# Seven of the first eight top-k units run in the residual stage, and each attention tile's first scores issue before the previous tile ends

### Which function is being tuned?

```
x  = x + gate1 * (merged @ w_out)               # residual stage
h2 = rmsnorm(x) * (1 + scale2) + shift2
q  = (h2 @ w_pq).reshape(tokens, 8 heads, 2 halves, 128)        # PEER
s  = einsum(q, sub_keys)                        # 128 key scores per half
sv, si = top_k(s, 16)                           # per half
cs, ci = top_k(sv[0][:, None] + sv[1][None, :], 16)             # of 256 pairs
e  = si[0][ci // 16] * 128 + si[1][ci % 16]     # 16 experts per head, 128 per token
g  = softmax(cs)
x  = x + gate2 * sum(g * gelu(h2 . u[e]) * v[e])                # rows of u, v gathered
```

### What was edited?

The top-k code moves from `peer_stage` into a class `TopK`, whose tensors and semaphores outlive both stages; the bodies of its steps are the same. Units 0 to 6 are issued in `residual_stage`, one a tile from tile 3 on, with the loops unrolled; `peer_stage` starts at unit 7. The sub-keys are loaded at the start of the residual stage, and the transposed h2 of tile 0 is reloaded behind its own store. In attention, `score(i + 1, 0)` moves from the head of a step to the step before, ahead of its last transposes of probabilities, and the fills around it are dealt anew.

```diff
 # qkv_attn_stage, PE
+            score(0, 0)
             def step(i, rows1, rows2, rows3):
-                score(i, 0)
                 if rows2:
                     turn_h(i + 2, rows2)
...
                 score(i, 3)
                 weigh(i, 0)
-                fill(1)
                 if rows1 == P:
                     turn_q(i + 1)
-                fill(1)
+                fill(2)
                 turn_probs(i, 2)
                 if rows1 == P:
                     turn_k(i + 1)
-                fill(2)
+                fill(1)
+                if rows1 == P:
+                    score(i + 1, 0)
+                fill(1)
                 turn_probs(i, 3)
                 fill(2)
                 weigh(i, 1)
 # TopK, where a step waits
+    def score(self, pe, k):
+        pe.wait_ge(self.qT_moved, k + 1)
+        if k:
+            pe.wait_ge(self.keys_moved, k)
...
+    def turn_ids(self, pe, t):
+        pe.wait_ge(self.ids_ready, PH * (t + 1))
+        pe.wait_ge(self.gates_ready, PH * (t + 1))
+        pe.wait_ge(self.keys_moved, min(PH * (t + 1) + 1, self.UNITS))
...
+    def move_scores(self, act, k):
+        self.move(act, self.qT[:, :, r], self.psT[:, :, r], self.q_turned, k + 1, self.qT_moved)
+        if k:
+            act.wait_ge(self.top_step, self.TOP * k)
+        self.move(act, self.sc[r], self.pss[r], self.key_mult, k + 1, self.keys_moved)
 # residual_stage
+        def unit_of(i):
+            return i - 3 if 0 <= i - 3 < units else None
 # SP
+            top.load_small(sp, d)
             sp.dma_start(w_pq, d["w_pq"]).then_inc(d["w_peer_loaded"], 16)
...
+            for i in range(NT - 2):
+                load(i + 2, i % 2, P)
+                store(i, i % 2, P)
+                if i == 0:
+                    sp.wait_ge(out_stored[0], 48)
+                    top.load_h2T(sp, d, 0)
 # PE (mult(..., c) is half c of a tile's product with w_out)
+            for i in range(NT + 2):
+                u, rows = unit_of(i), NS if i == NT else P
+                if u is not None:
+                    top.turn_query(pe, u)
+                if i <= NT:
+                    mult(i, i % 2, rows, i // 2, 0)
+                if u is not None:
+                    top.score(pe, u)
+                if i <= NT:
+                    mult(i, i % 2, rows, i // 2, 1)
+                if unit_of(i + 1) is not None:
+                    if u is None:
+                        pe.wait_ge(top.w_loaded, 16)
+                        pe.wait_ge(top.small_loaded, 32)
+                    for part in range(4):
+                        top.query(pe, i - 2, part)
+                if i:
+                    turn(i - 1, (i - 1) % 2, NS if i - 1 == NT else P)
 # ACT
+            for i in range(NT + 2):
+                u = unit_of(i)
+                if u is not None:
+                    top.move_scores(act, u)
+                if i <= NT:
+                    square_x1(i, i % 2, NS if i == NT else P)
+                if unit_of(i + 1) is not None:
+                    top.move_query(act, i - 2)
+                if i:
+                    move_h2T(i - 1, (i - 1) % 2, NS if i - 1 == NT else P)
+                if u is not None:
+                    top.softmax_of(act, u)
 # DVE
+            for i in range(NT + 2):
+                u, rows = unit_of(i), NS if i == NT else P
+                if i <= NT:
+                    add_x(i, i % 2, rows, i // 2)
+                if u is not None:
+                    for half in range(2):
+                        top.best_keys(dve, u, half)
+                    for half in range(2):
+                        top.pair_scores(dve, u, half)
+                    for half in range(2):
+                        top.best_pairs(dve, u, half)
+                if i <= NT:
+                    make_h2(i, i % 2, rows)
+                if u is not None:
+                    for half in range(2):
+                        top.ids_and_gates(dve, u, half)
 # peer_stage
+        START = 4 * (first - PH) - AHEAD          # first = 7
...
-            for q in range(-QT - AHEAD, 0):
+            for q in range(START, 0):
```

More of the change, by code:

```diff
@@ L108, in sem, with __init__, sb @@
         return h
+class HighMemory(Memory):
+    def __init__(self, nc, ctx, size):
+        super().__init__(nc, ctx)
+        self.at = HighMemory.END - size
+    END = 229344
+    def sb(self, name, shape, dt=F32):
+        at = self.at
+        size = 4
+        for n in shape[1:]:
+            size *= n
+        self.at += -(-size // 32) * 32
+        assert self.at <= HighMemory.END, (name, self.at)
+        return self.nc.alloc_sbuf_tensor_at(name, shape, dt, offset=at)
 def mods_stage(nc, d, ident, hT, attnT):
@@ L1267, in _, with __init__, rows_of, load_small @@
             chunk(DK - 1, 1, DK // 2 - 1, last=True)
-def residual_stage(nc, d, ident, w, w_pq):
+EIGHTS = slice(0, 8), slice(8, 16)
+class TopK:
+    TOP = 19
+    UNITS = PH * (NT + 1)
+    def __init__(self, nc, m, d, ident, w):
+        self.nc, self.ident, self.w = nc, ident, w
+        self.keys = m.sb("sub_keys", [P, 2 * PH, NKEYS])
+        self.h2T = m.sb("h2T_now", [P, DK, P])
+        self.idf, self.gates = m.sb("ids_f", [P, PH * TOPK]), m.sb("half_gates", [P, PH * TOPK])
+        self.idsT = [m.sb(f"ids{b}", [P, P], U32) for b in range(2)]
+        self.gatesT = [m.sb(f"half_gates_T{b}", [P, P]) for b in range(2)]
+        self.q_sb = m.sb("q_sb", [P, 2 * PHALF])
+        self.qT = m.sb("qT_p", [P, 2, P])
+        self.sc = m.sb("key_scores", [P, 2, NKEYS])
+        self.sc2 = m.sb("key_scores_rest", [P, 2, NKEYS])
+        self.top = m.sb("top_scores", [P, 2, TOPK])
+        self.topi = m.sb("top_keys", [P, 2, TOPK], U32)
+        self.topf = m.sb("top_keys_f", [P, 2, TOPK])
+        self.cand = m.sb("pair_scores", [P, TOPK, TOPK])
+        self.cand2 = m.sb("pair_scores_rest", [P, TOPK * TOPK])
+        self.cs = m.sb("best_scores", [P, TOPK])
+        self.ci = m.sb("best_pairs", [P, TOPK], U32)
+        self.pair = m.sb("pair_halves", [P, 2, TOPK], U32)
+        self.iota = m.sb("iota16", [P, TOPK])
+        self.pick = m.sb("pick", [P, 2, TOPK, TOPK])
+        self.picked = m.sb("picked", [P, 2, TOPK])
+        self.nmax, self.esum, self.rsum = m.sb("neg_best", [P, 1]), m.sb("exp_sum", [P, 1]), m.sb("exp_rsum", [P, 1])
+        self.ex = m.sb("exp_best", [P, TOPK])
+        bank_q = m.ps("ps_query", [P, 4, P])
+        self.psq, self.psT = bank_q[:, 0:2, :].rearrange("p a n -> p (a n)"), bank_q[:, 2:4, :]
+        bank_s = m.ps("ps_scores", [P, 4, P])
+        self.pss, self.psX = bank_s[:, 0:2, :], bank_s[:, 2:4, :]
+        self.w_loaded, self.small_loaded, self.h2T_loaded = d["w_peer_loaded"], m.sem("small3_loaded"), m.sem("h2T_loaded")
+        self.q_mult, self.q_moved, self.q_turned, self.qT_moved = m.sem("q_mult"), m.sem("q_moved3"), m.sem("q_turned3"), m.sem("qT_moved")
+        self.key_mult, self.keys_moved, self.top_step, self.pick_step = m.sem("key_mult"), m.sem("keys_moved"), m.sem("top_step"), m.sem("pick_step")
+        self.softmax_in, self.exp_done, self.ids_ready, self.gates_ready = m.sem("softmax_in"), m.sem("exp_done"), m.sem("ids_ready"), m.sem("gates_ready")
+        self.x_turned, self.idsT_ready, self.gatesT_ready = m.sem("x_turned"), m.sem("idsT_ready"), m.sem("gatesT_ready")
+    @staticmethod
+    def rows_of(k):
+        return NS if k >= PH * NT else P
+    def load_small(self, sp, d):
+        sp.dma_start(self.iota[:], d["iota"].partition_broadcast(P)).then_inc(self.small_loaded, 16)
+        sp.dma_start(self.keys[:], d["subkT"]).then_inc(self.small_loaded, 16)
+    def load_h2T(self, sp, d, t):
+        n = NS if t == NT else P
+        if t:
+            sp.wait_ge(self.q_mult, PH * t)
+        sp.dma_start(self.h2T[:, :, 0:n], d["h2T"][t].rearrange("p (k n) -> p k n", n=P)[:, :, 0:n]).then_inc(self.h2T_loaded, 16)
+    def query(self, pe, k, part):
+        r = slice(0, self.rows_of(k))
+        h = k % PH
+        if h == 0 and part == 0:
+            pe.wait_ge(self.h2T_loaded, 16 * (k // PH + 1))
+        if k and part == 0:
+            pe.wait_ge(self.qT_moved, k)
+        for c in (2 * part, 2 * part + 1):
+            mm = self.nc.tensor.matmul(self.psq[r, :], self.h2T[:, c, r], self.w[:, c, h * 2 * PHALF:(h + 1) * 2 * PHALF], start=(c == 0), stop=(c == DK - 1))
+        if part == 3:
+            mm.then_inc(self.q_mult, 1)
+    def turn_query(self, pe, k):
+        r = slice(0, self.rows_of(k))
+        pe.wait_ge(self.q_moved, k + 1)
+        for p in range(2):
+            mm = self.nc.tensor.transpose(self.psT[:, p, r], self.q_sb[r, p * P:(p + 1) * P], self.ident[r, r])
+        mm.then_inc(self.q_turned, 1)
+    def score(self, pe, k):
+        r = slice(0, self.rows_of(k))
+        h = k % PH
+        pe.wait_ge(self.qT_moved, k + 1)
+        if k:
+            pe.wait_ge(self.keys_moved, k)
+        if k > PH:
+            pe.wait_ge(self.gatesT_ready, (k - 1) // PH)
+        for p in range(2):
```

(194 more changed lines are left out.)

170 lines of the change are left out of this document (10 added, 160 removed).

### What does the profiler show before the change?

How to read it: one execution, slowest core, us unless ns; L and a number is a source line. 1 busy time by engine, 2 the same in 40 slices (tenths; PEclk the granted TensorE clock), 3 DMA queues, 4 the chain that set the end, 5 groups by cost and what they waited for, 6 DMA issues and landing times.

```text
span 4281.5 us, 45123 instructions
## 1 busy us (share of the span) xinstructions
PE 3071.0 (72%) x16270; PEld 1506.5 (35%) x16270; DVE 2566.4 (60%) x6437; ACT 529.2 (12%) x1589; POOL 1120.6 (26%) x1191
## 2 busy tenths in 40 slices
PE   4787769999998767666666666666666666656665
PEld 1343349999994432222222222222222222211111
DVE  1466542222422487777777777777777777767765
ACT  1244421111201100000000000000000000000000
POOL 0122120000000023333333333333333333333332
PEclk8899859999999888888888888888888888878877
DMA  8000012121336369999999999999999999989998
GB/s 318 27 12 10 4 61 65 65 64 59 103 136 233 103 277 419 416 412 408 417 411 409 418 414 405 421 413 413 417 411 414 412 413 415 415 361 414 416 416 354
DMA packets 203076, 1259.97 MB, mean 294 GB/s; under 512 B 27792, under 2 KB 38656, under 8 KB 65728
## 3 DMA queue, kind: packets, MB, share of 16 engines
q0 software_dynamic: 152064, 1107.36, 62.9%
q1 hardware_dynamic: 50810, 150.04, 10.0%
HBM read 1226.42 MB, written 32.93 MB: 294 GB/s over the span
## 4 chain that ended last, share of the span: by engine, by line
DMA 28%; PE 21%; issue 7%; DVE 4%; POOL 4%; ACT 0%; DVEq 0%; SPq 0%; POOLq 0%; ACTq 0%
DMA rows<-in_uv,ids 28%; PE acc_peer L1737 12%; PE ps_h_spread L1725 8%; POOL rows L1604 4%; DVE rows L1782 2%; PE ps_query L1682 1%; DMA h2T_now<-h2T_d 1%; PE ps_scores L1702 0%; DVE dots L1782 0%; PE ps_query L1690 0%; ACT qT_p L1615 0%; DMA sub_keys<-in_subkT 0%; DVE picked L1863 0%; DVE pick L1860 0%; DVE pick L1857 0%
## 5 line engine op out<-in xcount | busy, mean ns | idle before, releaser
L1782 DVE CUSTOM_DVE_ANT_0 rows<-rows,ps_h_spread 128x1024 f32<-128x1024 f32 x1056 | 1280.4, 1220 | 655.4 <-DMA rows<-in_uv,ids 323.1
L1604 POOL DMA_INDIRECT rows<-in_uv,ids x1056 | 996.3, 943 | 1821.7 <-PE acc_peer L1737 1479.4
L1725 PE MATMUL ps_h_spread<-h_now,ident 32*128 32x512 f32 x4224 | 732.9, 768 | 894.8 <-DVE dots L1782 886.6
L1737 PE MATMUL acc_peer<-rows,coef_spread 128*32 128x512 f32 x4224 | 772.2, 870 | 1.0 <-DVE coef_spread L1799 1.0
L1725 PEld LDWEIGHTS ps_h_spread<-h_now,ident 32*128 32x128 f32 x4224 | 188.4, 209 | 1224.4 <-DVE dots L1782 1149.0
L1737 PEld LDWEIGHTS acc_peer<-rows,coef_spread 128*32 128x32 f32 x4224 | 142.4, 142 | 593.6 <-issue 481.7
L1682 PE MATMUL ps_query<-wide,h2T_now 128*128 128x256 f32 (+1 forms) x1152 | 328.7, 414 | 28.3 <-DMA sub_keys<-in_subkT 14.3
L953 PE MATMUL conv_bank<-hi_part,w_hi 128*128 128x352 f32 x960 | 310.4, 323 | 3.2 <-DVE w_lo L946 3.2
L953 PE MATMUL conv_bank<-h_lo,w_hi 128*128 128x352 f32 x960 | 308.3, 321 | 0.0
L953 PE MATMUL conv_bank<-hi_part,w_lo 128*128 128x352 f32 x960 | 307.9, 321 | 0.0
L1682 PEld LDWEIGHTS ps_query<-wide,h2T_now 128*128 128x128 f32 (+1 forms) x1152 | 205.8, 196 | 281.2 <-issue 242.6
(11 more groups left out here) (208 smaller groups left out, 3252.9 us busy)
## 6 DMA issues: line engine op xcount, KB each, us to landing
w_raw<-in_w_units SPq DMA_DIRECT2D x56, 512.0 KB, 3.6
rows<-in_uv,ids POOLq DMA_INDIRECT x1056
wide<-in_w_ada SPq DMA_DIRECT2D x6, 2048.0 KB, 16.7
w_ada<-in_w_ada SPq DMA_DIRECT2D x6, 2048.0 KB, 17.6
gates_d<-gate_tanh SPq DMA_DIRECT2D x16, 528.0 KB, 2.7
gate<-gates_d SPq DMA_DIRECT2D x16, 528.0 KB, 3.9
w_qkv<-in_w_qkv SPq DMA_DIRECT2D x3, 2048.0 KB, 18.8
merged_d<-merged SPq DMA_DIRECT2D x8, 528.0 KB, 5.1
```

Source lines behind the costliest of these rows:

```text
L1604: nc.gpsimd.indirect_dma_start(ring[r][:], None, d["uv"], bass.IndirectOffsetOnAxis(ap=idsT[t % 2][:, n:n + 1], axis=0)).then_inc(landed[r ...
L1725: mm = nc.tensor.matmul(psB[g % 2][:, c * HALF:(c + 1) * HALF], bc(ident[at:at + NS, col:col + 1], [NS, P]), h2[t % 2][at:at + NS, c * HAL ...
L1737: mm = nc.tensor.matmul(acc[NS * i:NS * i + NS, c * HALF:(c + 1) * HALF], spread[q % 4][:, i, :], ring[(G * q + i) % R][:, D + c * HALF:D ...
L1782: nc.vector.tensor_tensor_reduce(ring[r][:, 0:D], ring[r][:, 0:D], psB[g % 2][:], 1.0, 0.0, ALU.mult, ALU.add, a[q % 2][:, i:i + 1]).then_ ...
```

### How long did it take before?

| what | value |
|---|---|
| time, median of 3 runs | 4282.83 us (4280.99 to 4284.59) |
| the profiled execution: its own time / its span in the trace | 4283.35 us / 4281.5 us |
| busy, whole span | PE 72%, DVE 60%, POOL 26%, ACT 12% |
| `w_out` products of the residual stage (`psY`) | first at 1294.2 us, last at 1431.4 us |
| PEER block, first instruction | 1444.4 us |
| 1370 to 1390 us (residual) | PE busy 20.00 of 20.00 us at granted clock 1.00, DVE 6.86 us |
| 1480 to 1500 us (PEER, ahead of the gathers) | DVE busy 18.93 of 20.00 us, PE 14.38 us, DMA share 0.00 |
| 2000 to 4281 us (PEER, gathers) | DMA share 1.00 at 409 GB/s, DVE busy 1625 of 2281 us, PE 1491 us |
| chain that ended last, largest link | gathers `rows<-in_uv,ids`, 28% of the span |

### What happened to the run time?

Run time went down by 0.71%.

| | before | after |
|---|---|---|
| time, median | 4281.91 us (4280.71 to 4284.59, 4 runs) | 4251.63 us (4248.99 to 4256.11, 4 runs) |
| ratio | | 0.9929, 95% interval 0.9916 to 0.9941 |
| profiled execution: time / span | 4283.35 / 4281.5 us | 4252.19 / 4250.4 us |

A forecast was written before the change was run, and what follows sets the result against it. DMA was taken as full from the first gather on; 71 us less ahead of it minus 38 us in the residual stage gave 33 us net, plus 3 us allowed for attention: likeliest 4247 us, between 4226 and 4261 us.

The forecast's parts named there:

- The stretch ahead of the gathers: PEER block's start to first gather: 20 us in place of 90.6, from seven DVE units leaving (61 us) and earlier loads.
- PE pays 4.6 us a tile: Residual stage: query at 3.5 us, transpose, key scores and short ACT wait cost PE 4.6 us a tile, some 28 us.
- The block ends 23 us after the last product: End of the residual block: DVE must still finish units 5 and 6, so 23 us instead of 13, 10 us more.
- Attention gives about 3 us: Attention stage: DVE's 12.07 us idle ahead of a tile's first scores goes; 3 us allowed overall, mostly in the last tile.
- DMA is full from the first gather to the end: From the first gather at 1535.0 us onward: bringing that gather forward shortens the kernel one for one.
- The slower side: Residual tile becomes a chain, PE also waiting out DVE's 8.7 us: about 4315 us; chance of slower by over 0.2%, 0.03.
- The 93 us of that sum: Residual stage, slower case: loss over seven tiles if PE waits 8.7 us on DVE besides its own 4.6 us.

### Why was the prediction right?

The main cause of the 30.3 us is that the first gather is issued earlier, because seven of the eight serial units ahead of it have gone into a stage that DVE does not pace. In the traces the gather comes at 1497.5 us instead of 1535.0. With the units alone moved the kernel took 4257.5 us, 25.6 us less than before; with everything but the units changed it took 4277.4 us, 5.7 us less; with four of the units, 4260.0 us.

- *The stretch ahead of the gathers shrinks from 90.6 to about 20 us, 71 us less.* It took 18.0 us, 72.6 less: 61 us of it are seven units of 8.7 us, the rest mostly loads. With all eight units put back into it and only the loads early it took 80.2 us, so the loads made 10.4 us of it, where 10 had been read off the trace.
- *PE pays 4.6 us a tile in the residual stage, some 28 us up to the last product.* That part grew by 28.7 us, but the sum is made otherwise, and that the two agree is luck. A tile grew from 14.6 us (the prediction had 14.4) to 18.7 us, because PE found no wait for ACT to sit out: 25.0 us over the six tiles, 4.2 us a tile on average. The other 3.7 us came from a wait that the prediction did not have: the sub-keys, 1 MB, now load ahead of tile 2's input. PE's wait for that input grew by 3.0 us, and the product behind it took 0.7 us more, its first 5 us at a granted clock of 0.50 where it was 0.66. The timelines before and after:

```profile
1328.50 15.70 PE L1358 MATMUL psY<-w_out,mT 128*128 128x512 f32 x32 [3.34 <-DMA mT<-merged_d]
```

```profile
1327.70 16.45 PE L1581 MATMUL psY<-w_out,mT 128*128 128x512 f32 x32 [6.34 <-DMA mT<-merged_d]
```

  The Trainium skill's page "DMA: Bandwidth & Descriptors", section "Queues, rings and completion order", says that each DMA engine takes a queue's descriptors in the order of its ring; 3.0 us longer behind 1 MB more on SP's queue agrees with that. The wait is 5.4 to 6.4 us in all five kernels with the early load, one without any unit among them, and 2.7 to 3.3 us in the three without it.
- *The block ends 23 us after the last product instead of 13.* It was 22.5 us instead of 12.4: DVE finished units 5 and 6 there.
- *Attention gives about 3 us, though 12 us of DVE's idle time a tile goes.* From the first to the last move of scores out of PSUM the stage took 358.5 us instead of 361.6, 3.1 us less; in all traces it is 356.8 to 360.1 us with the attention part and 361.0 to 361.6 without. With the attention part alone the kernel took 4279.05 us, 4.0 us less, with an interval from 6.4 less to 1.3 more. The gain sits where it was put, in the last tile, which has no projections to fill PE. The weighted sums that close tile 6 are issued at 503.0 us before and 503.4 after, but the last move of scores is at 532.1 and 528.4 us. On a tile in the middle DVE waits 5.8, 5.1 and 4.2 us instead of once 12.1: the score that it waits for next is where PE's queue of work puts it.
- *DMA is full from the first gather to the end, so what brings that gather forward shortens the kernel one for one.* This is the term that was mis-sized, and the reason that 4247 us was 4.6 us too low. The gather came 37.5 us earlier in the trace, the time fell by 30.3. The stretch behind it took 2746.5 us in the trace of before and 2752.9 after; over the traces of eight kernels, whose instructions from the first gather on are the same, it runs from 2746.5 to 2754.8 us, with the trace of before at the low end. So 2746.5 us was no constant to build on. The first gather itself scatters as well: it came at 1535.0 and 1531.2 us in two kernels with the work of before, and at 1497.5 and 1503.3 us in two with the work of the changed one (each pair differs in addresses alone). By the means of these pairs it came 32.7 us earlier; less the 2.9 us by which the last tile grew (next point) that leaves an estimate of 29.8 us, near the 30.3 measured. Most of the stretch is bound by DMA: 411 or 412 GB/s at a DMA share of 1.00 from 1600 us to the store of tile 7's rows, in all eight traces. To the end it is not: in the last 20 us the share was 0.72 and then 0.09 before, 0.47 and then 0.09 after, so there the time is no longer DMA's. The Trainium skill, "Perfetto Trace Analysis", section "Roofline", puts the limit of a core that is active alone at its 16 DMA engines' 435 GB/s or so; 411 GB/s with all 16 occupied agrees with a limit of that kind.
- *What of the 6.4 us is settled and what is not.* The new addresses of the buffers are not the cause: the kernel before with its buffers at them took 4282.3 us against 4283.3, and the changed kernel with the ring back at its old ones 4253.7 us, no less than the 4251.6 of the changed kernel. Some 2.9 us lie in the last tile. All four kernels with units in the residual stage take 80.7 to 82.0 us there, all four without 78.7 to 79.0. Its last 16 matmuls run at a granted clock of 0.50 to 0.64 in the first kind, against 1.00, and take 2.90 to 3.64 us against 1.92, which explains 1 to 1.7 us. Why the clock stands lower at that point, and where the rest of the last tile's growth comes from, stays open. The other 3.5 us lie ahead of the last tile, where kernels with and without units spread over the same 5 us or so (2667 to 2673 us); that looks like scatter, with one trace of each kernel.

The slower side, PE waiting out a unit's 8.7 us on DVE in each tile, did not come about: DVE is done with a unit and idle for 5.2 us when the next product arrives, and PE has no idle time between 1381.65 and 1456.99 us. (The 93 us of that sum count seven tiles, where only six queries precede the last product, as the 28 us have it.)

### What carries over to other kernels?

Serial work on one engine ahead of a long stretch bound by something else is worth its whole length, if a stage before it has that engine idle; count what it costs the engine that paces that stage (here 4.2 us a tile of PE for 8.7 us of DVE), and what is left over when the stage ends (10 us here). An idle time that is taken away is no gain until the next wait of the same engine has been looked at: 12 us of it became three other waits on the tile that was looked at. Two traces of 4 ms can differ by 4 us in a stretch that nobody touched, so a term of that size, or its absence, needs more than one trace of before.

### What did the runs show of the hardware?

The same 16 matmuls at the very end of the kernel took 1.92 us at a granted clock of 1.00 (2.4 GHz) in four kernels, and 2.90 to 3.64 us at 0.64 to 0.50 (1.2 GHz for most or all of them) in four others. PE stood idle 1.01 to 1.88 us ahead of them in the first four and 2.06 to 2.86 us in the others. PE is busy for 72% of the whole kernel before and after, so that share does not say at which clock a single step of the last chain runs.

The residual stage shows the same where PE waits for tile 2's input. Behind a wait of 2.7 us the product took 14.0 us (two kernels), behind 3.3 us 15.7 us, and behind 5.4 to 6.4 us 16.3 to 17.1 us (five kernels).
